# Gathering expert tokens once, in expert order, instead of once per expert round

**Profile.** How to read it: one execution, slowest core, us unless ns; L and a number is a source line. 1 busy time by engine, 2 the same in 40 slices (tenths; PEclk the granted TensorE clock), 3 DMA queues, 4 the chain that set the end, 5 groups by cost and what they waited for, 6 DMA issues and landing times.

```text
span 2381.7 us, 42252 instructions
## 1 busy us (share of the span) xinstructions
PE 2271.2 (95%) x17824; PEld 1577.4 (66%) x17824; DVE 1019.0 (43%) x2159; ACT 495.7 (21%) x1057; POOL 0.2 (0%) x4
## 2 busy tenths in 40 slices
PE   6999899999998999999999999989999999799998
PEld 3554456999986444444444347558888887688997
DVE  2046757444513222222223317354444642547785
ACT  4010242332202111111112126311111001341111
POOL 0000000000000000000000000000000000000000
PEclk8999999999998999999999999999999999999999
DMA  8265697000162999999972120012222223014441
GB/s 362 88 257 233 257 382 312 28 4 4 38 263 108 415 421 422 422 422 422 422 326 108 43 89 19 36 53 89 89 89 89 89 89 111 36 54 142 162 175 54
DMA packets 59036, 430.18 MB, mean 181 GB/s; under 512 B 6528, under 2 KB 6784, under 8 KB 7296
## 3 DMA queue, kind: packets, MB, share of 16 engines
q1 hardware_dynamic: 57168, 416.31, 44.2%
q10 hardware_dynamic: 1712, 11.58, 1.3%
HBM read 426.81 MB, written 1.05 MB: 180 GB/s over the span
## 4 chain that ended last, share of the span: by engine, by line
PE 90%; DVE 5%; DMA 2%; ACT 1%; issue 1%; ACTq 0%; DVEq 0%
PE bank L566 87%; DMA ring<-in_w 2%; PE bank L714 2%; DVE normed L1729 1%; ACT normed L1404 0%; DMA arena<-in_xin 0%; DVE small L1765 0%; PE bank L1235 0%; DVE arena L1854 0%; PE bank L1244 0%; DVE normed L1748 0%; ACT arena L1550 0%; PE bank L610 0%; DVE arena L1798 0%; DVE arena L1796 0%
## 5 line engine op out<-in xcount | busy, mean ns | idle before, releaser
L566 PE MATMUL bank<-arena 64*64 64x64 f32 (+8 forms) x9512 | 928.3, 293 | 23.7 <-DVEq L507 12.5
L566 PEld LDWEIGHTS bank<-arena 64*64 64x64 f32 (+4 forms) x9512 | 681.7, 153 | 223.3 <-issue 174.9
L566 PE MATMUL bank<-normed,ring 128*128 128x256 f32 (+2 forms) x2048 | 561.0, 430 | 12.0 <-DVE normed L1748 5.5
L566 PEld LDWEIGHTS bank<-normed,ring 128*128 128x128 f32 x2048 | 367.0, 194 | 193.1 <-issue 150.2
L566 PE MATMUL bank<-ring,arena 128*64 128x512 f32 (+1 forms) x1008 | 208.4, 605 | 5.8 <-DMA ring<-in_w 3.6
L566 PE MATMUL bank<-arena,ring 128*128 128x256 f32 (+1 forms) x1104 | 206.9, 338 | 4.1 <-DVE arena L2336 3.6
L566 PEld LDWEIGHTS bank<-arena,ring 128*128 128x128 f32 x1104 | 177.9, 191 | 21.9 <-DVE arena L2336 4.2
L566 PEld LDWEIGHTS bank<-ring,arena 128*64 128x64 f32 (+1 forms) x1008 | 62.7, 133 | 137.2 <-issue 117.7
L2170 DVE TENSOR_TENSOR arena<-arena,bank 128x512 f32<-128x512 f32 x72 | 49.5, 687 | 138.3 <-PE bank L566 138.2
L1765 DVE TENSOR_REDUCE small<-bank 128x1 f32<-128x512 f32 (+1 forms) x112 | 63.8, 609 | 92.0 <-PE bank L566 91.9
L1648 ACT ACTIVATE arena<-arena 128x256 f32<-128x256 f32 (+1 forms) x88 | 31.9, 363 | 342.0 <-DVE arena L2333 216.6
(11 more groups left out here) (333 smaller groups left out, 1777.2 us busy)
## 6 DMA issues: line engine op xcount, KB each, us to landing
ring<-in_w SPq DMA_DIRECT2D x298, 1024.0 KB, 8.0
arena<-in_w SPq DMA_DIRECT2D x99, 1024.0 KB, 12.2
arena<-in_xin ACTq DMA_DIRECT2D x1, 2048.0 KB, 8.8
arena<-in_nab ACTq DMA_DIRECT2D x1, 2048.0 KB, 12.1
con<-in_con ACTq DMA_DIRECT2D x1, 1472.5 KB, 13.9
sw<-in_sw ACTq DMA_DIRECT2D x1, 1280.0 KB, 5.6
sw<-in_sw ACTq DMA_DIRECT2D x1, 1168.0 KB, 19.7
arena<-in_xin ACTq DMA_DIRECT2D x1, 1024.0 KB, 4.8
```

The lines of the kernel that those rows point to most:

```text
L566: return nc.tensor.matmul(o, l, r, start=start, stop=stop, **kw)
```

**Starting point.**

| what | value |
|---|---|
| time, median of 3 runs | 2386.32 us (2385.64 to 2386.45) |
| profiled execution, its own time | 2383.5 us |
| its span | 2381.7 us |
| mean granted PE clock | 0.979 of full |
| PE busy | 2271.2 us (95%) |
| HBM read | 426.81 MB |
| DMA issues of weight tiles | 298 to the ring, 99 to `arena`, 1024 KB each |

**Reference program.**

```python
f_l = modulate(x, norm2_g[l], mod[:, 3], mod[:, 4]).reshape(B * L, D)      # 256 x 1024
x = x + mod[:, 5] * hier_moe(f_l, w_router_group, w_router_expert, w_exp_gate, w_exp_up, w_exp_down)
# hier_moe: y[t] = sum over t's two experts e of  g[t,e] * (silu(f[t] @ gate[e]) * (f[t] @ up[e])) @ down[e]
```

**Patch.** The tokens are gathered once. DVE counts, for each expert, the routes of all experts before it, and gives each route a rank from 0 to 511 in expert order. It writes two 0/1 matrices `dense[i]` (128 tokens x 512 ranks), and PE multiplies the tokens by them: 8 results of 128 x 512, 16 matmuls of 512 columns, copied by ACT and DVE in turn to `A` (the buffer `normed`, widened by 64 columns). A table `lane_start` holds the first rank of each lane.

In a round DVE loads the two lane starts into registers (`lanes_at`) and copies 8 x 64 columns for each lane from `A` to `hte` (`lanes_filled`). PE's two gathers, ACT's two copies to `hte` and DVE's four operations that write `sel` leave the round; PE waits for `lanes_filled` ahead of the two transposes of `selg`. The number of jobs in a round falls from 12 to 10.

```diff
@@ PE, before the loop
-            pe.wait_ge(S("selected"), 1)
-            gather(0)
             pe.wait_ge(S("counted"), 1)
             j = job("dve")
-            mm(b[0:NE, 0:1], C("tri")[0:NE, 0:NE], lcol[0:NE, 1:2], True, True)
-            last = mm(b[:, 1:2], ones[0:NE, :], lcol[0:NE, 1:2], True, True)
+            mm(b[:, 0:NE], ones[0:NE, :], before[0:NE, :], True, True)
+            mm(b[0:NE, 32:33], C("tri")[0:NE, 0:NE], lcol[0:NE, 0:1], True, True)
+            mm(b[0:NE, 33:34], C("tri")[0:NE, 0:NE], lcol[0:NE, 1:2], True, True)
+            last = mm(b[:, 34:35], ones[0:NE, :], lcol[0:NE, 1:2], True, True)
...
-            gather(1)
+            for k in range(KD):
+                j = job("dve" if k % 2 else "act")
+                for i in range(2):
+                    if k == 0:
+                        pe.wait_ge(S("dense_selected"), i + 1)
+                    last = mm(banks[j[0]][:, :], tok2[:, i, k * P:(k + 1) * P], dense[i], i == 0, i == 1)
+                done(j, last)
+            n_rounds = rounds(pe)
             pe.wait_ge(S("spare_cut"), 1)
...
             drained()
-            n_rounds = rounds(pe)
+            pe.wait_ge(S("lanes_filled"), 1)
@@ PE, in the round
                 turned = gave["act"]
-                pe.wait_ge(S("selected"), it + 2)
-                gather(0)
                 pe.wait_ge(st["back"]["act"], at("back_act", turned))
                 two_experts("act", actT, 1)
+                pe.wait_ge(S("lanes_filled"), it + 2)
                 j = job("dve")
...
-                gather(1)
                 two_experts("dve", actT, 1)
@@ DVE, ahead of the router's maxima
+            v.does(V.memset(lane_start[0:1, :], 0))
+            v.does(ts(r8[:, 196:204], C("iota")[:, 0:8], float(SLOTS), None, MUL))
+            v.does(tt(ranks.rearrange("p (x c) -> p x c", x=8), C("iota").unsqueeze(1).broadcast_to((P, 8, SLOTS)),
+                      r8[:, 196:204].unsqueeze(2).broadcast_to((P, 8, SLOTS)), ADD))
@@ DVE, after the places in each expert
-            chosen(0, sel, False).then_inc(S("selected"), 1)
+            v.signals(ts(before[0:NE, :], C("tri")[0:NE, 0:NE], lcol[0:NE, 0:1], None, MUL), "counted")
+            b = v.take()
+            v.does(tt(place, p32, b[:, 0:NE].unsqueeze(1).broadcast_to((P, 2, NE)), ADD))
+            v.does(V.tensor_copy(lane_start[0:1, 0:NE], b[0:1, 0:NE]))
+            v.does(V.tensor_copy(lcol[0:NE, 7:8], b[0:NE, 32:33]))
+            v.does(V.tensor_copy(lcol[0:NE, 2:3], b[0:NE, 33:34]))
+            v.gives(ts(lcol[:, 5:6], b[:, 34:35], 1.0, None, MAX))
+            for w in range(2):
+                v.does(tt(place_hit.rearrange("p (w x) -> p w x", w=2)[:, w, :].rearrange("p (i n) -> p i n", i=2),
+                          hit[:, 2 * w:2 * w + 2, :], place, MUL))
+            v.does(V.tensor_reduce(place_at, place_hit.rearrange("p (w n) -> p w n", w=4), AX, ADD))
+            for i in range(2):
+                v.does(ts(dense[i], ranks, place_at[:, i:i + 1], None, EQ))
+                v.signals(stt(out=dense[i], in0=ranks, scalar=place_at[:, 2 + i:3 + i], in1=dense[i], op0=EQ, op1=ADD),
+                          "dense_selected")
...
+            for k in range(1, KD, 2):
+                b = v.take()
+                v.given(V.tensor_copy(A[:, k, :], b[:, :]))
@@ DVE, last steps ahead of the loop, and the round
+            n_rounds = rounds(dve)
+            starts = lanes_at(0)
             dve.wait_ge(back["act"], marks["gathered"]["act"])
-            n_rounds = rounds(dve)
+            dve.wait_ge(back["dve"], v.n_back)
+            lanes_filled(starts)
...
+                starts = lanes_at(it + 1)
                 scattered(0)
-                chosen(it, selg, True)
-                chosen(it + 1, sel, False).then_inc(S("selected"), 1)
+                gates_chosen(it)
                 b = v.take()
                 dve.wait_ge(back_x["act"], v.at("back_act", marks["expert"]["act"] + 1))
                 v.given(tt(actv, sgl, b[:, :], MUL))
+                lanes_filled(starts)
                 scattered(1)
```

More of the change, by code:

```diff
@@ L241, in build @@
         Ht = sb("resid", KD * T)
-        At = sb("normed", KD * T)
+        At = sb("normed", KD * T + SLOTS)
         par = sb("par", PARAM_W)
@@ L255, in build @@
         eps_c = sb("eps_c", 3)
-        tots_t = sb("tots", 64)
-        tots = tots_t[:, :].rearrange("p (x c) -> p x c", x=8)
+        lane_start = sb("lane_start", COLS, I32)
+        tots = At[:, KD * T:KD * T + SLOTS].rearrange("p (x c) -> p x c", x=8)
         MX, LM, GNC = 148, 80, 96
@@ L265, in build @@
         H = Ht[:, :].rearrange("p (k t) -> p k t", k=KD)
-        A = At[:, :].rearrange("p (k t) -> p k t", k=KD)
+        A = At[:, 0:KD * T].rearrange("p (k t) -> p k t", k=KD)
         def C(name):
@@ L293, in build @@
         ring_x = [S(f"expert_weights_in_{i}") for i in range(BODY)]
-        ORDER = ("act", "dve", "dve", "dve", "dve", "dve", "act", "act", "act", "dve", "act", "dve")
+        ORDER = ("act", "dve", "dve", "dve", "dve", "dve", "act", "act", "dve", "dve")
         PER = {"n": len(ORDER) + 2, "act": ORDER.count("act"), "dve": ORDER.count("dve")}
@@ L383, in build @@
         hitg = region(6272 + 4 * NE, 4 * NE, "p (w n) -> p w n", w=4)
-        sel = region(4736, 2 * PAIR, "p (i n) -> p i n", i=2)
+        place, place_hit, place_at = region(4736, 2 * NE, "p (i n) -> p i n", i=2), region(4800, 4 * NE), region(4928, 4)
+        before, item_row = region(4936, NE), region(4968, SPARE + 1)
+        ranks, dense = region(7296, ROUTES), [region(6784, ROUTES), region(7808, ROUTES)]
         selg = region(4992, 2 * PAIR, "p (i n) -> p i n", i=2)
@@ L1187, in _ @@
             done(j, last)
-            gather(1)
+            pe.wait_ge(back["act"], tokens)
+            for k in range(KD):
[6 more added lines that the diff above has]
+            n_rounds = rounds(pe)
             pe.wait_ge(S("spare_cut"), 1)
@@ L1195, in _ @@
                 mm(b[:, (2 + i) * n:(3 + i) * n], gateT[0:NE, i * P:(i + 1) * P], in_item[0:NE, :], True, True)
-            last = mm(b[0:1, 4 * n:5 * n], C("number")[0:NE, :], in_item[0:NE, :], True, True)
+            mm(b[0:1, 4 * n:5 * n], C("number")[0:NE, :], in_item[0:NE, :], True, True)
+            last = mm(b[0:1, 5 * n:6 * n], lcol[0:NE, 7:8], in_item[0:NE, :], True, True)
             done(j, last)
@@ L1583, in _ @@
             act.dma_start(sw[:, 0:SW2_W], dram["sw2"]).then_inc(S("small_in"), 16)
-            for half in range(2):
+            for k in range(0, KD, 2):
                 b = a.take()
-                a.given(f(hte[:, half * 512:(half + 1) * 512], b[:, :], ACT.Copy))
+                a.given(f(A[:, k, :], b[:, :], ACT.Copy))
             n_rounds = rounds(act)
@@ L1597, in _ @@
                 b = a.take()
-                a.given(f(hte[:, 0:512], b[:, :], ACT.Copy))
-                b = a.take()
                 a.given(f(yex[:, 0:512], b[:, :], ACT.Copy))
-                b = a.take()
-                a.given(f(hte[:, 512:1024], b[:, :], ACT.Copy))
             a.it = None
@@ L2113, in _ @@
             v.does(ts(p32, p32, -1.0, None, ADD))
[L2115 to L2125, removed]
@@ L2127, in _ @@
-            chosen(0, sel, False).then_inc(S("selected"), 1)
             v.does(ts(lcol[0:NE, 1:2], lcol[0:NE, 0:1], float(SLOTS), None, ALU.is_gt))
             for y in range(2, SEQ // SLOTS):
-                ins = stt(out=lcol[0:NE, 1:2], in0=lcol[0:NE, 0:1], scalar=float(y * SLOTS), in1=lcol[0:NE, 1:2],
-                          op0=ALU.is_gt, op1=ADD)
-                v.does(ins) if y < SEQ // SLOTS - 1 else v.signals(ins, "counted")
+                v.does(stt(out=lcol[0:NE, 1:2], in0=lcol[0:NE, 0:1], scalar=float(y * SLOTS), in1=lcol[0:NE, 1:2],
+                           op0=ALU.is_gt, op1=ADD))
@@ L2134, in _ @@
+            v.does(V.tensor_reduce(place_at, place_hit.rearrange("p (w n) -> p w n", w=4), AX, ADD))
[3 more added lines that the diff above has]
+                          "dense_selected")
             v.does(ts(item64, C("iota")[:, 0:SPARE + 1], 1.0, float(SLOTS), ADD, MUL))
-            b = v.take()
-            v.does(ts(lcol[:, 5:6], b[:, 1:2], 1.0, None, MAX))
@@ L2137, in _ @@
-            v.gives(V.tensor_copy(lcol[0:NE, 2:3], b[0:NE, 0:1]))
             v.does(ts(lcol[:, 6:7], lcol[:, 5:6], float(FIRST), None, ADD))
@@ L2143, in _ @@
             v.does(ts(lcol[0:NE, 4:5], lcol[0:NE, 2:3], float(SLOTS), None, MUL))
+            v.does(tt(lcol[0:NE, 7:8], lcol[0:NE, 7:8], lcol[0:NE, 4:5], SUB))
             spots = C("iota")[0:NE, 0:SPARE + 1]
@@ L2157, in _, with gates_chosen @@
             v.does(V.tensor_copy(lane(weight), b[:, 2 * n:4 * n].rearrange("p (i n) -> p i n", i=2)))
+            v.does(tt(item_row[0:1, :], b[0:1, 5 * n:6 * n], item64[0:1, :], ADD))
             v.gives(V.tensor_copy(item_expert[0:1, :], b[0:1, 4 * n:5 * n]))
```

(18 more changed lines are left out.)

**Forecast.** PE set the pace with the DMA stream barely slower, so lighter rounds would soon wait for tiles. Stream start +18.6, loop -13.2, half clock +0.4 gave +5.8 us: median 2392.1 us, 0.24% more, range 2384 to 2399.

**Outcome.** The edit hardly moved the run time (+0.33%).

The changed kernel takes 2392.98 us (median of 6 runs, 2390.97 to 2396.70) against 2385.98 us for the kernel before beside it (6 runs, 2383.46 to 2387.17). The ratio is 1.0033, 95% interval 1.0020 to 1.0045: slower by a third of a per cent. Its profiled execution took 2391.8 us with a span of 2390.0 us. PE has 34 us less to do than in the earlier trace rows, and the kernel is slower.

What follows compares the result with a forecast made beforehand.

Steps and rivals of the forecast that it cites:

- 29.84 us a round for the DMA engines: Expert loop: landing lag grows 0.58 us a round, so 12 tiles need 29.84 us against PE's 29.26.
- The rival of a stream with headroom: Expert loop: 422 GB/s is only what PE asked for, so the kernel gets faster, some 2354 or 2378.5 us; chance 0.08.
- PE's round: Expert loop: without the gathers PE's round falls by 3.02 us, from 29.26 to 26.2 us.
- Lags and waits: Expert loop: four or five rounds of 26.2 us, lags to 23 to 26, then tile waits, 40 us in all.
- The start: Between router and loop: loop starts 17.8 us later, the weight stream 18.6 us later (bounds 15 and 21).
- Term 1: Between router and loop: DVE's three operations ahead of the maxima add 1.0 us.
- term 3: Between router and loop: the small product and its way to DVE take 1.3 us, reaching 754.8.
- Term 7: Ahead of the loop: PE's longer idle time may lengthen its half-clock stretch, 0.8 us more (bounds 0 and 1.5).
- The two terms for half clock: Dense gather loses 2.3 us (bounds 1.4 and 3.4); loop's start loses 0.8 more (bounds 0 and 1.5).
- The loop's gain: Expert loop: ends at 1248.7 instead of 1261.95 before the start's delay, gaining 13.2 us, not 51.
- the reserve: Expert loop: 6.5 us of allowed tile lateness left at the end, which the change can turn into time.
- the rival of a falling clock: Waiting rounds: PE's clock falls, costing +8 to +24 us over 11 rounds, 2400 to 2416 us; chance 0.12.

Runs made afterwards that it cites:

- experiment 3: Kernel before without both gathers, ACT's two copies and the four sel operations in the round, start unchanged: 2372.48 us, ratio 0.9957.
- experiment 5: Changed kernel without the dense gather's 16 matmuls and 8 copies: 2381.17 us, ratio 0.9992.
- experiment 6: Changed kernel with a shorter start: rank table written during second norm, spare lanes' product inside the dense gather, registers loaded earlier: 2384.41 us, ratio 1.0002.
- experiment 1: Changed kernel with rounds 1 to 15 loading only the even tiles, half of the loads: 2357.24 us, ratio 0.9893.
- experiment 2: Kernel before with rounds 1 to 15 loading only the even tiles, half of the loads: 2382.5 us, ratio 1.000.
- experiment 8: Changed kernel measured once more, nothing changed: 2391.09 us, ratio 1.0030.
- experiment 7: Kernel of experiment 6 with the spare round moved from the end to after the ninth round: 2376.75 us, ratio 0.9967.
- experiment 4: Kernel before without the second gather of each round and its copy by ACT, start unchanged: 2375.47 us, ratio 0.9966.

**Why the prediction was right, and where it was off.**

The prediction was 2392.1 us, 0.24% slower. The ratio measured is 1.0033 and, again, 1.0030, some 7 us. The sign and the mechanism held, and most terms with them; the size up to the loop's end is 5.5 us against 5.8.

- **Which limit is near.** The step from growing landing lags to "29.84 us a round for the DMA engines" held: 29.8 measured in four kernels (the changed one and experiments 3, 5 and 6) whose starts and rounds differ, and experiments 1 and 2 put PE on either side of it. Windows of 30 us in their waiting rounds show 421 to 423 GB/s at a DMA share of 1.01 or 1.02. The rival of a stream with headroom is out. The ceiling of 435 GB/s (the Trainium skill, DMA: Bandwidth & Descriptors, "Where 436 GB/s comes from") was not reached. The prediction took this ceiling for the pace to expect and called the trace's disagreement with it a finding; a rate below a ceiling is none. The same section notes 425 GB/s as measured for a 16 MB transfer, which is within 1% of the 422 here. It also says that between HBM and SBUF (the on-chip memory) the HBM side binds at some 358 GB/s; these runs are above that.
- **PE's round** was forecast at 26.2 us and is 26.45. The wait for ACT's copy to `actT`, foreseen with 0.86 us from the start of the removed gather, shows as 0.69 us a round in the waits. DVE's loads and copies, taken as nothing, cause no wait in the loop of experiment 1. The 0.25 us hardly count, since PE bounds only the first five rounds and what follows the last upper tile.
- **Lags and waits.** Five rounds at 26.4 us (forecast four or five), lags of up to 25.3 us (23 to 26), then 29.82 us. The waits for tiles are 28.0 us in all, not 40. A waiting round has 0.60 + 1.32 + 0.79 = 2.7 us of them and 0.7 behind ACT, which the forecast counted as waits for tiles. The remaining 0.7 us of the 3.4 between the two paces shows as busy time (26.42 against 25.71 in the windows): a half product that starts anew after a wait has 3.65 us in the records, where 3.43 was counted for one within a run.
- **The start.** With the 1.0 us of chance taken off, the stream starts 18.4 us later; forecast 18.6. Term 1 is 1.1 for 1.0. DVE has the small product's result 0.4 later than in term 3, since its wait is 1.60 and not 1.3. The gather takes 15.4 us (from 757.47 to about 772.9) for 16.0: the loss at half clock is 1.7, not 2.3. What follows takes 6.1 us for 6.7: product 1.2, six operations 1.1, loads 2.3, copies 0.9, entry 0.6. Term 7 is 1.2 (9.74 against 8.50 us for the first gate product), not 0.8. Errors of both signs nearly cancel, which is luck. The two terms for half clock also differ between executions of the same kernel: in experiment 8 the record of the gather is 1.3 us longer (17.74 against 16.48) and the first product 1.1 us shorter.
- **The loop's gain** is 12.9 us by the changed kernel's own first issue, for 13.2. PE starts the half of the up product that needs the last upper tile here (before, then after):

```profile
1215.63 5.52 PE L566 MATMUL bank<-arena 128*64 128x512 f32 x20
...
1225.70 5.57 PE L568 MATMUL bank<-arena 128*64 128x512 f32 x20 [0.79 <-DMA arena<-in_w]
```

Before, the tile landed at 1209.8, 441.6 us after the first issue, and waited 5.8 us for PE; after, it landed at 1225.56, 440.0 us after, and waited 0.1. From there to the last copy it is 46.4 us before and 40.8 after. The gain is therefore 1.6 from the stream, 5.7 from the reserve and 5.6 from lighter work behind the last tile. The prediction's sum holds all three, but its sentence that the reserve, "not PE's work", is what the change can turn into time is too narrow: nearly half of the gain is PE's work in the last two rounds. Experiments 6 and 7 show the rule behind the term: the end of the loop is the first issue plus the stream plus what PE does after the last upper tile.
- **PE's clock in the waiting rounds** stayed at 1.00 (second window), with gaps of at most 1.3 us between products of 3.65 us and 3.5 idle in 29.9. It was still 1.00 to the loop's end and 12 us past it, so the 0.4 us that the sum holds for half clock in the last round did not come. Nor did the rival of a falling clock. For it the prediction called on the Trainium skill (TensorE: Matmul & The Clock Gate, "HAM oscillation — how this bites in real kernels") and said that by it this case would come. That does not follow: the kernel told of there waits longer for each load than it computes on it, and here PE computes for several times as long as it waits. No run here shows that case.
- **What the sum left out** is the time after the loop. From 0.7 us past the last copy's start to the end of the span it is 1119.0 us before and 1122.8 after, with the same instructions. PE's stretches at half clock differ: added up from windows of 2 us, they are 45.8 us before and 55.8 after. The longest of those that differ is 2153.2 to 2166.9 us after, 2148.2 to 2155.0 before. Over all ten profiles the time goes nearly in step with this sum, from 1118.8 us with 46.2 at half clock (experiment 6) to 1123.9 with 63.0 (experiment 1). The expectation of experiment 8 named two stretches: the one near 1280 us is half as long there (3.4 for 6.8 us), the one from 2153 is back. Neither belongs to the changed kernel alone: experiment 8 has 1122.1 us, and experiment 4, with the old start and no table, has 1122.1 too and the same late stretch (granted clock 0.54 in 15 us). Experiment 2, with the round and start of before, has 1119.7, and experiment 6, the changed kernel with a shorter start, 1118.8. So the profile's total of +8.3 us overstates the change. The medians give +7.0 and, again, +6.5; by the ratios it is 7.9 (interval 4.8 to 10.7) and 7.2 (4.5 to 9.8), which 5.5 fits. Part of the gap may lie in the profile of before: from the router's start to the loop's end it has 525.1 us, and experiment 2, the same rounds with no half clock in its first product, 524.2. Against that the change costs 6.3. Whether the rest is chance or the shift itself, which moves where the half-clock stretches fall, stays open: one or two profiles for each version do not tell.

**What to carry to other kernels.**

Before work is taken from a busy engine, read whether the landing lag of its loads grows from round to round: the growth gives the transfers' own pace. If that pace is slower than the lighter round, the round can win only the reserve between landing and use, and the lighter work behind the last tile (here 5.7 and 5.6 us). When a stream bounds a loop, move its first issue earlier and put the rounds that need few bytes where they leave backlog to work off, not last; here that was worth 5.6 us (4.5 by the start of experiment 7) and 11.0 us, while 34 us less of PE work was worth less than it cost to arrange.

**What was not expected.**

- The second and third register loads in a row are cheaper than the first: on DVE 0.56 us for the number of rounds and 0.33 and 0.31 for the two lane starts, each with 0.2 us of register arithmetic behind it.
- In experiment 6, 2.6 us less idle time ahead of the loop (2.37 against 4.93) came with a first gate product at full clock, which saved a further 2.65 us. The idle time alone does not set this price. First gate products of experiments 2, 7 and 8, with the idle time in brackets:

```profile
761.29 7.09 PE L566 MATMUL bank<-ring,arena 128*64 128x512 f32 x32 [2.16 <-issue]
...
777.39 8.78 PE L573 MATMUL bank<-ring,arena 128*64 128x512 f32 x32 [2.34 <-DVE arena L2189]
...
782.11 8.68 PE L568 MATMUL bank<-ring,arena 128*64 128x512 f32 x32 [4.93 <-DVE arena L2181]
```

With 2.2 to 2.4 us of idle time three profiles have 7.09 us, all at full clock, and three have 8.5 to 8.8. With 4.9 to 5.4 us all four have a stretch at half clock, of 8.7 to 10.0 us in all, and the changed kernel alone has both 9.74 and 8.68. What decides between the two at the shorter idle time stays open.
- In experiment 5, PE was granted half clock from 747.2 to 774.5 us, without the dense gather: PE ran only small products with gaps there and was still at 1.2 GHz in the loop's first product, which took 9.99 us. In the changed kernel the clock was full from 760.6, 3.1 us into the gather, and in experiment 8 from 765, some 5.7 us into it.
